# Encoder block tail: one table load for the last roots, residual sums ahead of the scalings, the last row tile in halves

**Profiler page.** The page is one execution under the profiler, slowest core; times in us unless marked ns, Lnnn a source line. Parts: engine busy times, 40 slices in busy tenths (PEclk is TensorE's granted clock), DMA queues, the critical chain, the costliest instruction groups (busy, mean ns, idle before and its releaser), DMA issues.

```text
span 1482.9 us, 23797 instructions; the slowest of 8 cores (1466.2 to 1482.9 us)
## 1 busy us (share of the span) xinstructions
PE 1359.3 (92%) x7880; PEld 670.9 (45%) x7880; DVE 788.8 (53%) x1183; ACT 600.9 (41%) x825; POOL 299.4 (20%) x236
## 2 busy tenths in 40 slices
PE   0959999999998998799899998979999999999995
PEld 0324444444554454355455554434444444444442
DVE  1434555454554564455455567666656666574533
ACT  2225555554553342233233342234444444544454
POOL 0100211111021322000000003343332424142320
PEclk9969999999999999899999999999999999999998
DMA  9834766765587757868853528756564737363531
GB/s 212 196 92 100 194 175 175 196 175 138 107 168 148 150 108 129 124 119 137 163 124 82 110 63 220 160 146 175 177 183 137 198 122 213 128 185 119 175 103 80
DMA packets 162502, 219.01 MB, mean 148 GB/s; under 512 B 50974, under 2 KB 99623, under 8 KB 161232
## 3 DMA queue, kind: packets, MB, share of 16 engines
q1 hardware_dynamic: 121312, 141.99, 35.0%
q0 software_dynamic: 28896, 41.68, 19.2%
q10 hardware_dynamic: 12176, 33.82, 7.1%
HBM read 208.19 MB, written 50.94 MB: 175 GB/s over the span
## 4 chain that ended last, share of the span: by engine, by line
PE 70%; DMA 13%; DVE 6%; issue 3%; SPq 3%; ACT 2%; POOL 0%; ACTq 0%; DVEq 0%; POOLq 0%
PE p_pj L836 10%; PE p_pj L844 7%; DMA o_scr<-s_odb 6%; PE p_st L996 6%; PE p_od L975 5%; PE p_pj L855 4%; PE p_st L836 4%; PE p_pj L852 3%; PE p_st L1007 3%; PE p_st L951 3%; PE p_pj L996 3%; PE p_st L1018 3%; PE p_od L996 3%; PE p_st L920 2%; DMA s_masks<-pd_scr 2%
## 5 line engine op out<-in xcount | busy, mean ns | idle before, releaser
L1148 ACT ACTIVATE s_psb<-p_st 128x1024 bf16<-128x1024 f32 x192 | 183.1, 987 | 294.6 <-PE p_st L951 173.7
L836 PE MATMUL p_pj<-s_ws,s_xnb 128*128 128x512 bf16 x720 | 170.4, 383 | 0.0
L844 PE MATMUL p_pj<-s_xnb,s_ws 128*128 128x320 bf16 (+3 forms) x1008 | 166.5, 315 | 0.0
L1384 DVE COPY s_odb<-p_od 128x1024 f32<-128x1024 f32 x96 | 117.2, 1220 | 39.8 <-DMA o_scr<-s_odb 35.6
L1612 POOL TENSOR_TENSOR s_o<-s_o,s_o 128x512 f32<-128x512 f32 x60 | 93.5, 1559 | 209.5 <-DMA s_o<-o_scr 204.9
L1375 DVE TENSOR_TENSOR s_pmb<-s_psb,s_masks 128x1024 bf16<-128x1024 bf16 x128 | 89.5, 699 | 85.5 <-ACT s_psb L1148 60.2
L1602 POOL TENSOR_TENSOR s_merged<-s_mg 128x512 bf16<-128x512 f32 x64 | 87.5, 1367 | 228.5 <-DVE s_mg L1427 228.5
L1570 POOL TENSOR_SCALAR s_ws<-s_stg,s_gain 128x512 bf16<-128x512 f32 x48 | 75.8, 1589 | 264.1 <-DMA s_stg<-w_in 264.1
L844 PEld LDWEIGHTS p_pj<-s_xnb,s_ws 128*128 128x128 bf16 x1008 | 92.4, 98 | 71.5 <-issue 1.6
L975 PE MATMUL p_od<-s_pmb,s_va 128*128 128x256 bf16 (+2 forms) x960 | 103.5, 250 | 13.6 <-DVE s_odb L1384 10.3
L1281 DVE TENSOR_TENSOR s_kb<-p_pj,s_rb 128x320 bf16<-128x320 f32 (+3 forms) x126 | 65.2, 528 | 74.8 <-PE p_pj L844 74.5
(11 more groups left out here) (195 smaller groups left out, 2041.5 us busy)
## 6 DMA issues: line engine op xcount, KB each, us to landing
o_scr<-s_odb SPq DMA_DIRECT2D x192, 128.0 KB, 3.8
s_o<-o_scr SPq DMA_DIRECT2D x90, 256.0 KB, 5.4
s_rowb<-x ACTq DMA_DIRECT2D x39, 512.0 KB, 10.4
s_xt<-x_nat SPq DMA_DIRECT2D x32, 512.0 KB, 6.5
s_xnb<-x_res POOLq DMA_DIRECT2D x12, 1280.0 KB, 14.3
s_xres<-x SPq DMA_DIRECT2D x28, 512.0 KB, 5.0
out<-s_xres SPq DMA_DIRECT2D x28, 512.0 KB, 3.1
s_stg<-w_in ACTq DMA_DIRECT2D x12, 1024.0 KB, 12.6
```

The costliest lines, as they stand in the source:

```text
L836: ins = PE.matmul(out, lhsT=xtokens(S, t, dc), rhs=w[:, 2, dc, :] if kind == "v" else wai[:, dc, :], start=(dc == 0), stop=(dc == 7))
L844: ins = PE.matmul(out[:, 0:n], lhsT=w[:, 0, dc, 128 * p:128 * p + 128], rhs=x[:, dc, c0:c0 + n], start=(dc == 0), stop=(dc == 7))
L1148: ACT.activation(out=psb[n % 2][:, :, 0:m], in_=st_of(u, half)[:, :, 0:m], func=AF.Exp, scale=0.125).then_inc(sem("exp"), 1)
L1384: DVE.tensor_copy(out=odb[u % 2][:, :, :], in_=od[:, :, :]).then_inc(sem("od"), 1)
```

**Starting point.**

| what | value |
|---|---|
| measured, median of three runs | 1491.81 us (1484.99 to 1504.38) |
| the profiled execution's own span, slowest core | 1482.9 us |
| spans of the 8 cores | 1466.2 to 1482.9 us |
| PE busy | 1359.3 us (92%) |
| DVE busy | 788.8 us (53%) |
| ACT busy | 600.9 us (41%) |
| POOL busy | 299.4 us (20%) |
| 1456 to 1462 us: PE, DVE, ACT busy | 6.00, 2.69, 2.73 us of 6 |
| 1468 to 1474 us: PE, DVE, ACT busy | 0.00, 2.69, 2.73 us of 6 |

**Reference program.**

```python
def _rmsnorm(x, g):
    r = lax.rsqrt(jnp.mean(x * x, axis=-1, keepdims=True) + RMS_EPS)
    return x * r * g

for l in range(DEPTH):                       # DEPTH = 1, x is (4, 8192, 1024) float32
    h = _rmsnorm(x, norm_gain[l])
    z = h @ w_in[l]                          # (1024, 8192)
    a_in, a_gate, q, k, v, b_gp, g_logits = jnp.split(z, splits, axis=-1)
    y_a = (_multiscale_pool(a_in, w_pool[l], pool_scale[l]) * jax.nn.silu(a_gate)) @ w_proj_a[l]
    att = _dilated_attention(q, k, v, rel_bias)
    y_b = (att * jax.nn.silu(b_gp)) @ w_proj_b[l]
    gates = jax.nn.sigmoid(g_logits.reshape(B, S, 2, D) + b_gate[l])
    merged = gates[:, :, 0] * y_a + gates[:, :, 1] * y_b
    x = x + merged @ w_out[l]
return _rmsnorm(x, final_gain)
```

**Modification.** For row tiles 28 to 31 the table of the root is loaded once, at the start of the ninth round, and no more in `last_stats`. In the ninth round VectorE scales tile 28 after the residuals of tile 29, and so on, with tile 31's scaling after the loop. For tile 31 ScalarE takes the squares of each half by itself: the first half's sum, scaled by 1/D and with epsilon added, becomes the bias of the root of the second half's. Tile 31 is scaled in two halves, the first stored by SyncE's queue, the second by ScalarE's.

```diff
--- before.py
+++ after.py
@@ -368,6 +368,7 @@
     fss = small("fss", [128, 4], F32)
     frt = small("frt", [128, 4], F32)
     frs = small("frs", [128, 4], F32)
+    fse = small("fse", [128, 4], F32)
 
     masks = at("masks", MASK, [128, 24, 256], BF16)
     ws = [at(f"ws{i}", o, [128, 3, 8, 512], BF16) for i, o in enumerate((WS0, WS1))]
@@ -672,6 +673,10 @@
 
         def out(c, ti):
             n = 4 * c + ti
+            if n == 31:
+                sp.wait_ge("fin", 32)
+                SP.dma_start(out=out_d.ap()[3968:4096, 0:512], in_=res_tile(31)[0][:, 0:512]).then_inc(sem(("out", "end")), 16)
+                return
             sp.wait_ge("fin", n + 1)
             SP.dma_start(out=out_d.ap()[128 * n:128 * n + 128, :],
                          in_=res_tile(n)[0][:, :]).then_inc(sem(("out", n % 3 if n < 28 else "end")), 16)
@@ -1168,8 +1173,25 @@
             act.wait_ge("fsq", n + 1)
             if n >= 4:
                 act.wait_ge("frs", n - 3)
-            ACT.preload_act_table_set("sqrt_and_others")
+            if n < 28:
+                ACT.preload_act_table_set("sqrt_and_others")
             ACT.activation(out=frt[:, ti:ti + 1], in_=fss[:, ti:ti + 1], func=AF.Sqrt, bias=epsc[:, :], scale=1.0 / D).then_inc(sem("frt"), 1)
+
+        def end_stats(half):
+
+            cols = slice(512 * half, 512 * half + 512)
+            act.wait_ge(*K.at["res", 7, 6 + half])
+            if half == 0:
+                act.wait_ge("fsq", 31)
+            ACT.activation(out=sq2[:, cols], in_=res_tile(31)[0][:, cols], func=AF.Square,
+                           accum_out=fse[:, half:half + 1]).then_inc(sem("fsqe"), 1)
+            act.wait_ge("fsqe", half + 1)
+            if half == 0:
+                ACT.activation(out=fse[:, 2:3], in_=fse[:, 0:1], func=AF.Identity, bias=epsc[:, :], scale=1.0 / D).then_inc(sem("fsum"), 1)
+                return
+            act.wait_ge("fsum", 1)
+            act.wait_ge("frs", 28)
+            ACT.activation(out=frt[:, 3:4], in_=fse[:, 1:2], func=AF.Sqrt, bias=fse[:, 2:3], scale=1.0 / D).then_inc(sem("frt"), 1)
 
         rows(4)
         ACT.preload_act_table_set("natural_log_exp_and_others")
@@ -1213,10 +1235,16 @@
                     evac(("x", c + 1, oc))
                 if c < 8:
                     tanh(("gb", c, oc), ("th", "gb", c, oc), hbias[:, 8 + oc:9 + oc])
-                if c > 0 and oc % 2:
+                if c == 8 and oc == 0:
+                    ACT.preload_act_table_set("sqrt_and_others")
+                if c == 8 and oc >= 6:
+                    end_stats(oc - 6)
+                elif c > 0 and oc % 2:
                     last_stats(c - 1, oc // 2)
                     if c < 8:
                         ACT.preload_act_table_set("exp_and_others")
+        act.wait_ge("fin", 33)
+        ACT.dma_start(out=out_d.ap()[3968:4096, 512:1024], in_=res_tile(31)[0][:, 512:1024]).then_inc(sem(("out", "end")), 16)
 
     def dve_program():
         def convert(n):
@@ -1445,6 +1473,12 @@
             DVE.reciprocal(out=frs[:, ti:ti + 1], in_=frt[:, ti:ti + 1]).then_inc(sem("frs"), 1)
             dve.wait_ge("frs", n + 1)
             tile = res_tile(n)[0]
+            if n == 31:
+                for half in range(2):
+                    cols = slice(512 * half, 512 * half + 512)
+                    DVE.scalar_tensor_tensor(out=tile[:, cols], in0=tile[:, cols], scalar=frs[:, ti:ti + 1], in1=fgb[:, cols],
+                                             op0=ALU.mult, op1=ALU.mult).then_inc(sem("fin"), 1)
+                return
             DVE.scalar_tensor_tensor(out=tile[:, :], in0=tile[:, :], scalar=frs[:, ti:ti + 1], in1=fgb[:, :],
                                      op0=ALU.mult, op1=ALU.mult).then_inc(sem("fin"), 1)
 
@@ -1538,8 +1572,12 @@
                     denominators()
                 if c + 1 < 8 and oc >= 4:
                     attended(c + 1, oc - 4)
-                if c > 0 and oc % 2:
+                if c == 8:
+                    if oc in (3, 5, 7):
+                        final(7, (oc - 3) // 2)
+                elif c > 0 and oc % 2:
                     final(c - 1, oc // 2)
+        final(7, 3)
 
     def pool_program():
         def x_in(S):
@@ -1669,7 +1707,7 @@
     pool_program()
     for k in range(3):
         sp.wait_ge(("out", k), 16 * len(range(k, 28, 3)))
-    sp.wait_ge(("out", "end"), 64)
+    sp.wait_ge(("out", "end"), 80)
     es.close()
     return nc
```

**Forecast.** The prediction took a serial VectorE-ScalarE loop to bound the kernel's end: last product 1465.5, root by 1467.6, reciprocal 1468.1, half scalings 1469.5, store 1472.1, 10.8 us under 1482.9. From the 1491.8 median this gave 1481 us, range 1473 to 1491.

**After the run.** New time over old: 0.9851, so faster.

In the first measurement the changed kernel took 1471.05 us (median of six; lowest 1464.19) and the kernel before, run beside it, 1491.49 us. The ratio is 0.9851, 95% interval 0.9807 to 0.9895: 22 us, where 10.8 were forecast, and just under the low end of the range. Executions in which a whole die ran at a lower clock, or that took over 1.5% longer than the fastest of their kernel, are left out of the ratios here and of the means of the later measurements; in this measurement that takes out 1613 and 1688 us of the changed kernel, and its other four executions have a mean of 1468.2 us.

A forecast was written before the change was run, and what follows sets the result against it.

The forecast's parts named there:

- 10.8 were forecast: At the kernel's end: span ends at 1472.1 instead of 1482.9 us, a gain of 10.8 us or 0.7%.
- the low end of the range: Whole kernel's time: 1473 us, the lower limit of the range 1473 to 1491 around the predicted 1481 us.
- What bounds the end: Behind the last output product: a serial VectorE-ScalarE loop, 5.95 us per row tile, not TensorE; 17.4 us of work follow.
- the pace of TensorE: Last row tiles: TensorE could deliver a tile's two output products in about 3.8 us (twice 1.89).
- The sum of the tail: From last product's end at 1465.5 us through residual, square sum, root, reciprocal, half scalings and store to 1472.1.
- The last store: Last half tile's store: lands 2.6 us after the half scalings end at 1469.5, at 1472.1 us.
- The half square with its readout: Last half of the last tile: square sum with readout some 0.9 us, estimated from 1.06 for a whole row.
- the tile before or the queued stores: Kernel's end: previous tile's scaling (1.28 us) costs at most 1 us; last half's store, queued behind two others, perhaps 1 more.
- Applied to the measured median: 1491.8 - 10.8 = 1481.0: Whole kernel: the end's gain of 10.8 us taken off the measured median of before, 1491.8, gives 1481.0 us.
- strongest way to the slower side: Whole kernel: gain real but smaller than the execution spread of 1485 to 1504 us, so the median comes out near 1496.

The follow-up runs named there:

- third measurement: The whole change unedited, measured a third time against the kernel before: 1474.44 us against 1486.84 (medians), ratio 0.9939.
- second measurement: The whole change unedited, measured again with the kernel before beside it: 1468.04 us (median) against 1484.79, ratio 0.9856.

**Why the prediction was right about the mechanism and wrong about the time.**

**What bounds the end: right.** The prediction said that at the end, mostly behind TensorE's last output product, row tiles went round a serial loop, 5.95 us each: VectorE would not add the next residual before it had scaled the last tile, and the scaling waited for a square sum, a table load and a root on ScalarE. Call the time behind that product the tail. With one table load for the last four tiles in place of four, and nothing else changed, a round took 4.67 us and the tail shrank from 17.4 to 12.3 us, 5.1 us or four table loads of 1.28. With the order alone changed, each tile's residual ahead of the scaling of the tile before, the last residual started 0.1 us behind TensorE and the tail was 8.3 us. Only the pace of TensorE was read too slow, about 3.8 us per tile: in the trace of the kernel before, 32 matmuls, two tiles, ran in 7.07 us, or 3.5 each. No term of the sum rests on it.

The Trainium skill, page "ScalarE: Activation LUTs", section "What ACT_TABLE_LOAD costs", puts a switch at about 1.28 us for the load and about 1.38 us more for a drain. The load agrees with the trace (1.28); the second part does not show here, as each load removed gave back 1.28 us and no more. Here the measurement decides. The same page's section "Table sets: the hidden batching unit" advises to group calls by table set, which is what this edit does for the last four roots.

**The main cause of the measured outcome: that tail, 17.4 us on every core before and 6.4 us on every core after.** That tail is 11.0 us of the 22.4 us that the first measurement showed in means, and of 12.9 us over all executions. The steps add up in this way: order alone 8.3 us, order and single load together 7.0, and with the last tile's halves on two queues 6.35. The order carries 9.1 of the 11.0 us. The two large parts overlap, as 5.1 and 9.1 would make 14.2 and gave 10.4: once the residuals run ahead, three of the four loads are hidden behind TensorE, and only the last still counts.

**The sum of the tail: right to 0.3 us.** The prediction put the end 6.6 us behind the last output product; it was 6.35. The last store was taken as 2.6 us, where a half tile landed in 2.3. The half square with its readout was taken as 0.9 us and took 0.73 (1462.84 to 1463.57), but the handovers around it took that back: the root was made 2.1 us behind the product, as forecast. The fears that the tile before or the queued stores would cost a microsecond each did not come true: that scaling ended at 1464.21, and the last reciprocal started at 1464.23, 0.17 us after its root, as it had done before the change (1478.46 to 1478.63); and the last half tile took no longer to land than the first.

**The step that failed: "Applied to the measured median: 1491.8 - 10.8 = 1481.0".** The 10.8 us were sound. The number that they were taken from was not, and neither was the silent assumption, a term put at nothing, that the slowest core would stand as far over the mean of the eight in the sample after as in the sample before. The median of three executions, 1491.8, lay well above what this kernel takes: 41 later executions had a mean of 1484.4 us. The prediction named the spread of 1485 to 1504 as its strongest way to the slower side, and left out that the same spread could carry the result the other way. The first measurement's 22.4 us, in means 1490.6 to 1468.2, divide so: 11.0 us are the tail; 6.2 us are a sample of the kernel before that lay above its later mean (1490.6 - 1484.4), 2.8 of them from its one execution of 1504.4 us; 5.2 us are a sample of the changed kernel that lay below what the tail accounts for (1484.4 - 11.0 = 1473.4, less 1468.2), and 4.1 of these are the slowest core, which stood 11.4 us over the mean of the eight where that of the kernel before later stood 15.5. A third measurement of the same changed kernel gave 0.9939, interval 0.9909 to 0.9969, which holds 11 of 1485 us (0.9926) and not the first 0.985.

**A rival that fell, and what stays open.** The second measurement gave 0.9856 again (0.9885 by the means), and for a while a steady gain in the 1450 us ahead of the tail was the better story. Three things speak against it: the mean of the eight cores, tail taken off, was nearly the same before and after (1449.7 and 1448.0 us in that measurement, 1451.2 and 1449.5 in the third); a kernel with the instructions of before and only other semaphore numbers gave 0.9985, interval 0.995 to 1.0021; and the third measurement's interval leaves out 0.985. A small effect ahead of the tail, of one or two us, can't be excluded.

Open is why the slowest core stood 11.4 and 11.9 us over the mean in the first two measurements of the changed kernel and 18.3 in the third. Ten executions stand on each side, with standard deviations of 2.1 and 2.7 us, so the step of 6.6 us has a standard error of 1.1, and the scatter of single executions does not explain it. The second measurement ran on chip 14 and the third on chip 0, but there the kernel before stood 16.2 and 14.7 us over its mean, and the kernels with only part of the change 17.4 and 18.6 on chip 14 and 16.6 on chip 0, so the chip alone does not explain it either. Whether the tight cores belong to the changed kernel under some condition was not tested; it would take that kernel loaded many times on one chip, and on several.

**What to carry to other kernels.**

Find the last instruction of the bounding engine and read what stands behind it as a kernel of its own: a per-tile loop between two engines in program order costs its full round there, and issuing the next tile's input step ahead of the last tile's output step was worth more here than taking the table load out of the round (9.1 us against 5.1, and the load was then worth only 1.3). Price the tail from the trace, since it repeats to about 0.1 us (one core of 64 was 0.3 us off); but for the whole time of an eight-core kernel, leave room on both sides for where the samples lie: three executions left the level of before open by 7 us, more than half of this gain, and the same pair of kernels lay 17.0 us apart in one measurement and 9.1 in another. Compare the mean of the eight cores too, which gained 12.8 and 12.7 us in these two.

**What the runs showed of the hardware that was not expected.**

- The slowest of eight cores stands 15 us over their mean in an ordinary execution (1484.4 against 1467.8, the device time being about 1 us over the slowest span), and not always the same core. In one trace the slow core lost 17.4 us in five waits of TensorE at block edges, another core of the same execution 2.4 us. Behind one such wait of 4.4 us the clock was at half for 3.4 us and eight matmuls took 3.52 us in place of 1.89, so that the wait was paid for again in the clock. But these waits alone do not tell the slow cores: over the 64 cores of eight traces a core's distance from the mean goes with them at a correlation of 0.31, with all of TensorE's waits at 0.85, about 1.2 us of span for each us waited. What sets the waits off was not followed up.
- An operation's part that does not shrink: the square over 512 columns took 0.63 us and over 1024 1.06, so that halving the tile made two instructions of 1.26 us in all out of one of 1.06. The halves still pay, since only the second stands behind the last residual.
- With three 512 KB stores issued about 3.4 us apart and the last tile in halves on two queues, 0.7 us apart, the whole tiles landed in a median of 2.6 us as before (one took 3.1) and each half in 2.3.
